# Seven column orders for the gate and up matmuls of a two-block network

**Profiler page.** The page is one execution under the profiler, slowest core; times in us unless marked ns, Lnnn a source line. Parts: engine busy times, 40 slices in busy tenths (PEclk is TensorE's granted clock), DMA queues, the critical chain, the costliest instruction groups (busy, mean ns, idle before and its releaser), DMA issues.

```text
span 1301.5 us, 15335 instructions
## 1 busy us (share of the span) xinstructions
PE 1264.1 (97%) x5883; PEld 1003.9 (77%) x5883; DVE 687.3 (53%) x975; ACT 557.3 (43%) x849; POOL 400.8 (31%) x306
## 2 busy tenths in 40 slices
PE   7999999999999999999999998999989999999998
PEld 5777886878888888888888765655667888888886
DVE  4977434352236312211496444476467858668636
ACT  5596325352222212222464433655356355453442
POOL 4434532645555544544564431211400000000000
PEclk9999999999999999999999998999988999999999
DMA  6423121323333333332442231101216251512431
GB/s 178 155 57 95 50 65 49 113 75 113 98 97 97 97 99 96 97 94 85 113 97 76 72 64 49 49 33 33 81 37 205 79 182 33 178 49 65 146 114 65
DMA packets 193775, 118.10 MB, mean 91 GB/s; under 512 B 22740, under 2 KB 182688, under 8 KB 193320
## 3 DMA queue, kind: packets, MB, share of 16 engines
q1 hardware_dynamic: 192600, 114.17, 30.2%
q10 hardware_dynamic: 976, 2.90, 0.6%
q0 software_dynamic: 128, 0.07, 0.0%
HBM read 112.65 MB, written 4.47 MB: 90 GB/s over the span
## 4 chain that ended last, share of the span: by engine, by line
PE 82%; DVE 6%; ACT 3%; issue 1%; POOL 1%; DMA 0%; SPq 0%; DVEq 0%; ACTq 0%
PE bank L2274 14%; PE bank L2275 14%; PE bank L2276 14%; PE bank L1331 4%; PE bank L1333 4%; PE bank L1332 4%; PE aux L1345 3%; PE aux L1344 3%; PE aux L1343 3%; PE aux L1167 1%; PE bank L1227 1%; PE aux L1155 1%; PE aux L1243 1%; PE aux L1169 1%; DVE cc L1753 1%
## 5 line engine op out<-in xcount | busy, mean ns | idle before, releaser
L2234 POOL TENSOR_TENSOR wl<-raw,wh 128x512 fp32r<-128x512 f32 (+1 forms) x282 | 382.5, 1380 | 543.1 <-ACT wh L2647 543.1
L2647 ACT CAST wh<-raw 128x1024 fp32r<-128x1024 f32 (+1 forms) x177 | 183.2, 1039 | 293.9 <-PE bank L2276 239.5
L2274 PE MATMUL bank<-ah,wh 128*128 128x512 f32 x656 | 262.1, 399 | 0.5 <-DVE craw L3057 0.4
L2276 PE MATMUL bank<-al,wh 128*128 128x512 f32 x656 | 256.1, 390 | 0.0
L2275 PE MATMUL bank<-ah,wl 128*128 128x512 f32 x656 | 256.0, 390 | 0.0
L2274 PEld LDWEIGHTS bank<-ah,wh 128*128 128x128 f32 x656 | 123.4, 188 | 31.6 <-issue 6.5
L2276 PEld LDWEIGHTS bank<-al,wh 128*128 128x128 f32 x656 | 123.4, 188 | 26.0
L2275 PEld LDWEIGHTS bank<-ah,wl 128*128 128x128 f32 x656 | 123.5, 188 | 25.8 <-issue 1.2
L998 DVE TENSOR_TENSOR y<-bank,sg 128x512 f32<-128x512 f32 x22 | 15.2, 692 | 156.0 <-PE bank L2276 150.5
L2274 PE MATMUL bank<-yh,wh 128*128 128x512 f32 x240 | 93.5, 389 | 0.0
L2275 PE MATMUL bank<-yh,wl 128*128 128x512 f32 x240 | 93.4, 389 | 0.0
(11 more groups left out here) (468 smaller groups left out, 2225.2 us busy)
## 6 DMA issues: line engine op xcount, KB each, us to landing
raw<-in_w_up SPq DMA_DIRECT2D x54, 512.0 KB, 3.9
raw<-in_w_in SPq DMA_DIRECT2D x39, 512.0 KB, 3.9
raw<-in_w_down SPq DMA_DIRECT2D x24, 512.0 KB, 3.8
raw<-in_w_gate SPq DMA_DIRECT2D x22, 512.0 KB, 3.8
raw<-in_w_out SPq DMA_DIRECT2D x16, 512.0 KB, 3.6
quad_z<-in_w_down SPq DMA_DIRECT2D x12, 512.0 KB, 4.9
raw<-in_ple_gate SPq DMA_DIRECT2D x8, 512.0 KB, 3.8
raw<-in_w_down SPq DMA_DIRECT2D x8, 384.0 KB, 3.4
```

The source lines that it names most:

```text
L2234: nc.gpsimd.tensor_tensor(wl[pl.slot[b]][:, half], raw[b % RAW][:, half], wh[pl.slot[b]][:, half].bitcast(F32), ALU.subtract).then_inc(wl_ ...
L2274: nc.tensor.matmul(ps, h[:, c:c + P], mh[:, k, :], start=(n == 0), stop=False)
L2276: last = nc.tensor.matmul(ps, h[:, c:c + P], ml[:, k, :], start=False, stop=(n == nk - 1))
L2647: nc.scalar.copy(wh[pl.slot[b]][:, 0:w], raw_of(b)[:, 0:w]).then_inc(wh_ready, 1)
```

**Timings so far.**

- median of 3 runs: 1301.33 us (1300.63 to 1301.39)
- span of the profiled execution: 1301.5 us
- TensorE matmul (PE) busy: 1264.1 us, 97% of the span, 5883 instructions
- TensorE weight load (PEld) busy: 1003.9 us, 77%
- VectorE, ScalarE, GpSimd busy: 687.3, 557.3, 400.8 us
- chain that ended last, by engine: PE 82%, DVE 6%, ACT 3%

**Task.**

```python
def rms_norm(x, g):
    xf = x.astype(jnp.float32)
    y = xf * lax.rsqrt(jnp.mean(xf * xf, axis=-1, keepdims=True) + EPS)
    return (y * g.astype(jnp.float32)).astype(x.dtype)
...
    h = rms_norm(x, norm2_g[i])
    ff = jax.nn.silu(jnp.einsum('bsd,df->bsf', h, w_gate[i])) * jnp.einsum('bsd,df->bsf', h, w_up[i])
    x = x + jnp.einsum('bsf,fd->bsd', ff, w_down[i])
```

**Modification.**

`ordered` views the 512 columns as pairs of runs of `n` columns and goes through the first run of each pair, then through the second ones. It is applied alike to the moving operand in SBUF and to the PSUM bank, so that a column's result lands where it did before. `RUNS` gives plain order (0) or runs of 4, 8, 16, 32, 64 or 128 columns, by the sum of the tile's indices (c, j), so a gate tile and its up tile have the same order. Down tiles and all other kinds keep the plain order.

```diff
+RUNS = (0, 4, 8, 16, 32, 64, 128)
...
+            def ordered(ap, run):
+
+                if run == 0:
+                    return ap
+                return ap.rearrange("p (a b n) -> p b a n", b=2, n=run)
+
             def gemm(kind, idx, mov=None, ready=None, order=None, part=None, into=None):
...
                 mh, ml = mov or (ah, al)
                 h, l = wh[pl.slot[b]], wl[pl.slot[b]]
+                run = RUNS[sum(idx) % len(RUNS)] if kind in ("gate", "up") else 0
                 ps = (bank[t % NBANK] if into is None else into)[:, :]
...
-                    nc.tensor.matmul(ps, h[:, c:c + P], mh[:, k, :], start=(n == 0), stop=False)
-                    nc.tensor.matmul(ps, l[:, c:c + P], mh[:, k, :], start=False, stop=False)
-                    last = nc.tensor.matmul(ps, h[:, c:c + P], ml[:, k, :], start=False, stop=(n == nk - 1))
+                    hk, lk = (ordered(m[:, k, :], run) for m in (mh, ml))
+                    to = ordered(ps, run)
+                    nc.tensor.matmul(to, h[:, c:c + P], hk, start=(n == 0), stop=False)
+                    nc.tensor.matmul(to, l[:, c:c + P], hk, start=False, stop=False)
+                    last = nc.tensor.matmul(to, h[:, c:c + P], lk, start=False, stop=(n == nk - 1))
```

**Predicted.** TensorE was taken to bound the gate and up tiles, with 864 reordered matmuls at 0.227 us making 196 us. No instruction, byte or stream time was added, so the forecast was 1301.4 us, range 1300.0 to 1330.0.

**Effect.** The edit hardly moved the run time (+0.35%).

The changed kernel took 1306.84 us (1304.69 to 1307.54, 5 runs) against 1301.39 us for the kernel before (1300.63 to 1303.13, 5 runs). The ratio is 1.0035, with a 95% interval of 1.0021 to 1.0049. That is 5.45 us slower.

A forecast was written before the change was run, and what follows sets the result against it.

The forecast's parts named there:

- likeliest case: Gate and up tiles of network 1: a new column order changes nothing in the time, 1301.4 us; chance of the same 0.61.
- runs of 4 at half pace: The 144 gate and up matmuls with runs of 4 stream at half pace, adding 33 us, for 1334 us.
- what an order costs comes out in full: TensorE sets the pace in gate and up tiles, so any added cadence reaches the end; one per cent would be 2 us.
- a column's pace wherever it lies: In reordered matmuls, operands are fetched and results written at a column's pace wherever the column lies, so nothing is added.
- The half on writing: Results of the reordered gate and up matmuls are written at a column's pace wherever the column lies, adding nothing.
- The half on fetching: Operands of the reordered gate and up matmuls are fetched at a column's pace wherever the column lies, adding nothing.
- short runs cost most: In gate and up tiles, jumps cost stream time when runs are short: 33 us for runs of 4, longer runs adding shares.
- The slower ending: Jumps cost stream time in gate and up tiles: 33 us from runs of 4, longer runs on top; chance of slower 0.37.
- no gain is to be had, since the plain order leaves no gap: Plain order in gate and up tiles already leaves no gap, so no order can gain; chance of faster 0.02.

**Why the prediction's range held and its likeliest case did not.**

The forecast was 1301.4 us, no change, with a range of 1300.0 to 1330.0 and chances of 0.61 for the same and 0.37 for slower. The kernel took 1306.84 us, 5.45 us more, a third of a per cent. That lies inside the range, and it is under the 2% within which two kernels count as the same. But the difference is clear of the noise, and the reason given for no change was wrong. That the range held is luck as to the mechanism: the only cost it had priced, runs of 4 at half pace, did not happen, and by its own sum that case ended at 1334 us, above the range.

In what follows a pair is a gate tile with its up tile, 48 matmuls, timed from one read of an up bank by VectorE to the next; with plain order it takes 10.88 us. "Runs of 16" means that 16 neighbouring columns are read, then the 16 next ones skipped, and so on, with the skipped ones read in a second pass: two interleaved ways.

**The main cause.** Reading the moving operand in two interleaved ways, in runs of 4 to 64 columns, slows the stream of the matmuls, and the busy stretch grows by that. With the order on the moving operand alone, the 21 pairs of gate and up tiles took 5.00 us more than before, pair by pair what the full change added; with the order on the bank alone they took 271.98 us, exactly as before. With runs of 16 in every one of these tiles the pairs took 13.44 us more, and the kernel 1316.03 us.

**Step that held: what an order costs comes out in full.** TensorE was said to set the pace without a gap. In the changed trace it is still busy for the whole stretch at a granted clock of 1.00 (2.4 GHz), and a cost of 5.00 us in the pairs stands beside a median 5.45 us higher; with runs of 16 in all tiles 13.44 us stand beside 15.0.

**Step that failed: a column's pace wherever it lies.** The likeliest case rested on operands being fetched and results being written at a column's pace wherever the column lies. The half on writing held: the bank written in six orders cost 0.00 us. The half on fetching failed: runs of 16 took 11.52 us a pair where plain took 10.88, which is 0.64 us / 48 = 13 ns, 6% of each matmul. Two rules of the Trainium skill stand beside this. "Advanced Engine Details and Errata", section "PSUM Cachelines", says that any non-contiguous pattern there slows matmuls significantly, and in its next line that every two consecutive elements should be contiguous; the run with the bank alone, in runs of at least four fp32 values, cost 0.00 us, which does not agree with the first line and agrees with the second. The same page of the Trainium skill, section "SBUF Cachelines", gives lines of 16 bytes and full speed within a line; all these runs are whole multiples of 16 bytes, and runs of 128 agree with 0.00 us added, but the cost of 0.64 us at runs of 16 doesn't follow from it.

**Step that failed: short runs cost most.** The slower ending was priced as half pace for runs of 4, 33 us, with longer runs adding their share on top. Runs of 4 added only 0.21 us a pair, about 0.6 us for their three pairs; the dear ones were 16 (0.64) and 32 (0.47), in all 1.9 and 1.4 of the 5.00 us, with 0.9 us for runs of 8 and 0.1 us for runs of 64. The cost doesn't follow the number of jumps.

**Step that failed: no gain is to be had, since the plain order leaves no gap.** In a test kernel with more interleaved ways, runs of 4 in four ways (every fourth run in one pass, four passes) took 10.74 us a pair, 0.14 us less than plain order. No idle time between records does not mean that the stream runs at its fastest.

**What stays open.** Why 16 and 32 are dear is not settled. With runs of 16 in 2, 4, 8 and 16 interleaved ways a pair took 0.64, 0.61, 0.24 and 0.64 us more than plain order, so neither run length nor the number of jumps decides by itself. Nor does the step from one run to the next: it is 32 columns for runs of 16 in two ways and for runs of 8 in four, which added 0.64 and 0.16 us. With these tiles cut to a quarter of their weight columns, and so to a quarter of the rows they write, plain pairs rose from 10.88 to 11.12 us while runs of 16 still took 11.51, so runs of 16 added 0.40 us in place of 0.64, and runs of 32 added 0.16 in place of 0.47. So what an order costs depends on more than the order; the shorter load didn't remove the cost of runs of 16, and whether the load or the narrower write moved the spacing is not shown. The Trainium skill, "TensorE: Matmul & The Clock Gate", section "Back-to-back issue gap", says that load and matmul together set the spacing; the plain pairs moved when both were cut, which agrees as far as it goes, and no run here shows how. A load with its columns in another order wasn't measured.

**What to carry to other kernels.**

Where TensorE's stream is the limit, the order in which a moving operand is read can be a cost of its own, up to 6% of a matmul here, while writing PSUM in the same two-way orders, in runs of 4 to 128 fp32 values, was free. So if a layout has to be permuted like this in a matmul, try the permutation on the bank first; orders with more ways were not run on the bank alone. Judge such a change by the spacing of starts, or by an event once a tile on the engine that waits, and not by busy shares, which stayed at 100% while these tiles ran.

**What the runs showed of the hardware.**

- Writing PSUM in two interleaved ways, in runs of 4 to 128 fp32 columns, cost 0.00 us: the 21 pairs of gate and up tiles took 271.98 us, as in plain order.
- The cost of reading the moving operand in two interleaved ways was not monotonic in the length of a run: 0.21, 0.28, 0.64, 0.47, 0.04 and 0.00 us a pair of tiles (48 matmuls) for runs of 4, 8, 16, 32, 64 and 128 fp32 columns.
- An interleaved order can beat the plain one: runs of 4 columns in four ways took 10.74 us a pair against 10.88 us.
- Tiles cut to 32 weight columns in place of 128, and so to 32 rows written, had load records of 108 in place of 188 ns, and their plain pairs took longer, 11.12 us against 10.88 us.
